# Issuing 32 intermediate stores from ScalarE in place of GpSimd

## The edit

The store that follows each copy of the `xq` and `xo` steps is issued by ScalarE itself, directly behind the copy and a wait for that copy's end; GpSimd's issues are taken out. Source, target, size, staging buffers and semaphores of the stores stay as they are.

```diff
@@ block.gpsimd @@
-            def store(n):
-                o, r = divmod(n, 16)
-                b, r = divmod(r, 8)
-                pool.wait_ge(free_act, free_count(SNO["xo" if o else "xq", b, r], "act"))
-                pool.dma_start((o_dram if o else s_dram)[r * P:(r + 1) * P, b * CW:(b + 1) * CW],
-                               stage_of(n)).then_inc(stored[stage_no(n)], 16)
-
...
-            at_step = {SNO["xo" if n >= 16 else "xq", n % 16 // 8, n % 8]: n for n in range(32)}
             for n in range(len(STEPS)):
                 if n in X_SQUARE:
                     rstd_of(("x", X_SQUARE[n]))
-                if n in at_step:
-                    store(at_step[n])
...
@@ block.scalar @@
                     nc.scalar.activation(stage_of(m), bank(n), ACT.Copy).then_inc(free_act, 1)
+                    act.wait_ge(free_act, free_count(n, "act"))
+                    act.dma_start((o_dram if kind == "xo" else s_dram)[t * P:(t + 1) * P, b * CW:(b + 1) * CW],
+                                  stage_of(m)).then_inc(stored[stage_no(m)], 16)
```

## What the kernel has to compute

```python
def memory_cross_attention(xn, memn, w_xq, w_xkv, w_xo):
    q = (xn @ w_xq).reshape(B, S, X_HEADS, X_HEAD_DIM)
    kv = memn @ w_xkv
    k = kv[..., :D_MODEL].reshape(B, N_MEM, X_HEADS, X_HEAD_DIM)
    v = kv[..., D_MODEL:].reshape(B, N_MEM, X_HEADS, X_HEAD_DIM)
    s = jnp.einsum('bshd,bmhd->bhsm', q, k) * (X_HEAD_DIM ** -0.5)
    p = jax.nn.softmax(s, axis=-1)
    o = jnp.einsum('bhsm,bmhd->bshd', p, v).reshape(B, S, D_MODEL)
    return o @ w_xo
```

## Where the time went without the edit

| | |
|---|---|
| time, median of 3 runs | 1327.31 us (1325.59 to 1327.61) |
| profiled execution: time, span | 1324.63 us, 1322.8 us |
| PE busy | 1279.7 us (97% of the span) |
| PE weight loads busy | 1076.0 us (81%) |
| VectorE (DVE) busy | 738.4 us (56%) |
| ScalarE (ACT) busy | 543.7 us (41%) |
| GpSimd (POOL) busy | 215.1 us (16%) |
| mean granted TensorE clock | 0.992 of full speed |

### Its profile

The page is one execution under the profiler, slowest core; times in us unless marked ns, Lnnn a source line. Parts: engine busy times, 40 slices in busy tenths (PEclk is TensorE's granted clock), DMA queues, the critical chain, the costliest instruction groups (busy, mean ns, idle before and its releaser), DMA issues.

```text
span 1322.8 us, 17023 instructions
## 1 busy us (share of the span) xinstructions
PE 1279.7 (97%) x6385; PEld 1076.0 (81%) x6385; DVE 738.4 (56%) x1117; ACT 543.7 (41%) x1030; POOL 215.1 (16%) x339
## 2 busy tenths in 40 slices
PE   6989999999999999999998999999999999999996
PEld 5888988778888888888876888888888888888885
DVE  4665241446442564454597666766666556555645
ACT  5776142332232553344463333333333334545431
POOL 1222000111000220002110000001555445000012
PEclk9999999999999999999998999999999999999998
DMA  6768121111132111112024555555455457897723
GB/s 238 258 238 304 56 64 33 38 43 49 61 131 80 48 34 48 64 49 96 34 79 169 192 195 184 200 188 191 148 175 181 152 190 242 270 344 240 231 86 116
DMA packets 75746, 189.70 MB, mean 143 GB/s; under 512 B 9440, under 2 KB 10000, under 8 KB 75664
## 3 DMA queue, kind: packets, MB, share of 16 engines
q1 hardware_dynamic: 64128, 151.35, 33.9%
q0 software_dynamic: 11488, 37.26, 7.6%
q10 hardware_dynamic: 48, 0.01, 0.0%
HBM read 137.20 MB, written 51.38 MB: 143 GB/s over the span
## 4 chain that ended last, share of the span: by engine, by line
PE 89%; DVE 4%; DMA 2%; ACT 2%; issue 1%; POOL 1%; DVEq 0%; SPq 0%; POOLq 0%; ACTq 0%
PE ps L1612 28%; PE ps L1614 28%; PE ps L1613 28%; PE ps L1637 2%; DMA tok<-in_x 1%; DVE w_lo L521 1%; ACT ps L837 1%; PE ps L1725 1%; ACT w_hi L512 0%; DMA wsT<-in_b_spatial 0%; DVE w_lo L1385 0%; POOL rstd L742 0%; PE ps L1699 0%; DMA raw<-in_w_xkv 0%; DMA score_weights<-stage_a 0%
## 5 line engine op out<-in xcount | busy, mean ns | idle before, releaser
L1612 PE MATMUL ps<-w_hi,act_hi 128*128 128x512 f32 (+1 forms) x704 | 273.4, 388 | 0.0
L1614 PE MATMUL ps<-w_hi,act_lo 128*128 128x512 f32 (+1 forms) x704 | 268.0, 381 | 0.0
L1613 PE MATMUL ps<-w_lo,act_hi 128*128 128x512 f32 (+1 forms) x704 | 267.6, 380 | 0.0
L1614 PEld LDWEIGHTS ps<-w_hi,act_lo 128*128 128x128 f32 x704 | 132.2, 188 | 25.5
L1612 PEld LDWEIGHTS ps<-w_hi,act_hi 128*128 128x128 f32 x704 | 132.3, 188 | 25.1 <-issue 1.5
L1613 PEld LDWEIGHTS ps<-w_lo,act_hi 128*128 128x128 f32 x704 | 132.4, 188 | 23.5
L1613 PE MATMUL ps<-act_lo,w_hi 128*128 128x512 f32 x384 | 149.4, 389 | 0.0
L1385 DVE TENSOR_TENSOR w_lo<-wraw,w_hi 128x512 fp32r<-128x512 f32 x132 | 98.4, 748 | 88.9 <-ACT w_hi L984 88.9
L1612 PE MATMUL ps<-sums_hi,w_hi 128*128 128x512 f32 x352 | 138.4, 393 | 6.4 <-ACT ffn L1036 3.9
L1614 PE MATMUL ps<-sums_hi,w_lo 128*128 128x512 f32 x352 | 137.9, 392 | 0.0
L984 ACT ACTIVATE w_hi<-wraw 128x512 fp32r<-128x512 f32 x132 | 82.6, 629 | 88.2 <-PE ps L1614 76.9
(11 more groups left out here) (241 smaller groups left out, 2176.4 us busy)
## 6 DMA issues: line engine op xcount, KB each, us to landing
wraw<-in_w_ffn_gu SPq DMA_DIRECT2D x44, 512.0 KB, 4.3
hidden_a<-ffn POOLq DMA_DIRECT2D x44, 256.0 KB, 2.8
hidden_s<-ffn POOLq DMA_DIRECT2D x44, 256.0 KB, 2.4
raw<-in_w_in SPq DMA_DIRECT2D x20, 512.0 KB, 3.9
wraw<-hidden_s SPq DMA_DIRECT2D x35, 256.0 KB, 3.4
raw<-in_w_xkv SPq DMA_DIRECT2D x16, 512.0 KB, 5.0
wraw<-down_sums SPq DMA_DIRECT2D x31, 256.0 KB, 4.8
wraw<-in_w_ffn_down SPq DMA_DIRECT2D x27, 256.0 KB, 4.2
```

Source lines behind the costliest of these rows:

```text
L1612: nc.tensor.matmul(out_, lh, rh, start=first, stop=False, skip_group_check=onto)
L1613: nc.tensor.matmul(out_, lh, rl, start=False, stop=False, skip_group_check=onto)
L1614: return nc.tensor.matmul(out_, ll, rh, start=False, stop=last, skip_group_check=onto)
```

## A guess before measuring

ScalarE and a nearly full TensorE bound the three store stretches, TensorE the end from 130 us. 5.5 us reaching TensorE, against a 0.85 us wait saved, gave about 5 us slower: 1332 us, between 1327 and 1338.

## Timing with the edit

New time over old: 1.006, so slower.

The changed kernel takes 1334.44 us (median of 5 runs, 1333.75 to 1335.12), the kernel before 1327.31 us in the same comparison (1324.35 to 1328.97): 7.1 us more, a ratio of 1.006 with a 95% interval of 1.0045 to 1.0074. The profiled execution took 1335.12 us, its span is 1333.4 us. That pair of executions differs by 10.5 us, more than the medians do, so positions in the two traces show where time goes and the medians show how much.

A forecast was written before the change was run, and what follows sets the result against it.

The forecast's parts named there:

- the direction and the mechanism: Three store stretches: ScalarE nearly full, lost time not got back on TensorE from 130 us; about 5 us slower, slower 0.68.
- The price of a store: ScalarE's stream, per store: 0.12 us forfeited by waiting, some 0.05 us to be seen, and the issue; about 0.5 us.
- What reaches TensorE: Three store stretches: bank slack and load waits hide a third to a half; 2, 1.5 and 2 us reach TensorE, 5.5 in all.
- ScalarE's delay, less its idle time: Three store stretches: 4, 4 and 8 us of cost, idle absorbs 0.76, 1.56 and 4.87; 3.2, 2.4 and 3.1 us left.
- holes of the first score stretch: First stretch, eight stores: of 3.2 us delay for ScalarE, some 2 us reach TensorE.
- holes of the second, less the wait for a landing: Second stretch, eight stores: of 2.4 us delay, 1.5 us reach TensorE; against it, a 0.85 us wait for a landing goes.
- holes of the output-weight stretch: Third stretch, sixteen stores: of 3.1 us delay for ScalarE, some 2 us reach TensorE.
- The wait for a store's landing: A split of the transposed input waited 0.85 us for a store's landing; ScalarE, coming later, will not wait.
- The opposite case: Both score stretches: earlier landings and row factors move input loads and transposes forward, bank slack hides issues; near 1324 us; faster 0.12.

## Review

### Why the prediction was right, and where its sizes were off

**The cause.** The change costs 7.1 us mainly because each of the 32 stores puts a hole into ScalarE's in-order stream: wait for the copy's end, issue for 0.33 us, then start again, 0.56 to 0.6 us in all, some 18 us for the 32. In the two score stretches others wait for what ScalarE does next. With the same issues moved behind ScalarE's next instruction the kernel took 1327.88 us beside 1333.28 us for the change and 1326.66 us for the kernel before: 5.4 of 6.6 us come back though nothing but the place of the wait and the issue differs. With GpSimd keeping the stores and ScalarE issuing a tiny transfer in the same place nothing came back (0.92% over before, of which its 4096 small rows are probably a part). The traces show the holes themselves: from its first copy to its last, the first score stretch took 12.8 us before, 16.3 us with the change and with the tiny transfers, and 12.7 us with the issues one instruction later.

**Right: the direction and the mechanism.** About 5 us of loss were forecast, because ScalarE was nearly full in the stretches with stores and the lost time would not be got back on TensorE. Behind the output-weight stretch the two traces run alike: 1183.9 us from there to the end before, 1184.6 us after.

**The price of a store: 0.5 us forecast, 0.56 to 0.6 us measured.** The issue was sized well from two early issues of ScalarE (0.28 and 0.32 us; measured 0.33). The missing part is the 0.09 to 0.10 us between the issue's end and the next instruction, which the sum left out.

**What reaches TensorE: near in two stretches, too little in the second, and two terms missing.** ScalarE's delay, less its idle time (3.2, 2.4 and 3.1 us were to be left), was to be hidden by a third to a half in PSUM slack and in the waits for loads. Along the chain of waits the pair of traces gives:

| term | forecast, us | in the two traces, us |
|---|---|---|
| holes of the first score stretch | 2 | 2.5 |
| holes of the second, less the wait for a landing | 1.5 less 0.5 | 2.5 |
| holes of the output-weight stretch | 2 | 1.5 |
| longer landing of an input tile's load | none | 1.85 |
| TensorE at its lower clock behind its pause | none | 1.5 |
| sum | 5 | 9.9 |

In the first stretch the chain leaves ScalarE before the last stores: SyncE's queue waits for a split and issues the load of an input tile 2.5 us late, and ScalarE's further lateness goes into its wait for that tile. In the output-weight stretch the chain runs over TensorE until 125 us, and 2 of ScalarE's 3.5 us are given back; with only those 16 stores on ScalarE the kernel lost 1.6 us. In the second score stretch nothing was hidden: 8.5 us of delay at its last copy were still 8.4 us at the next stretch's first, since ScalarE itself does the next things there that the others wait for, splits and squares of input tiles. The two traces lie further apart than the medians; by these the holes cost 5.4 us, close to the 5 us forecast.

**The wait for a store's landing did go, as forecast, but it was counted twice.** The transposed tile's 0.85 us became a wait of 0.53 us for ScalarE's own copy, and the two stores before it cost 0.25 us together (1.94 us from the first of the two copies to the tile before, 2.19 us after) in place of 1.1 us. But the 0.85 us are part of the 1.56 us of idle time that the sum had already let absorb the issues, so taking them off again made the forecast lower by about 0.5 us.

**The opposite case did not come.** It was that ScalarE's stores land sooner and GpSimd's row factors come earlier, so that the loads of the input move forward. From issue to landing the score weights' stores took 4.8 us in the median before and 4.4 us after, the output weights' 4.9 and 5.0 us. And one input tile that stands in the chain landed in 8.2 to 8.6 us in the four traces with score stores from ScalarE, against 6.3 to 7.0 us in the four with GpSimd's; TensorE's pause behind that load was 4.3 to 4.5 us against 2.2 to 2.9 us. The forecast had no term for this. With the lower clock behind the pause it may be the 1.2 us that remained when the holes were gone (interval 0.01% to 0.23%), but no kernel isolated it, and why the load lands later stays open.

**Wait or issue?** The prediction added the two. Apart, each is nearly free: the wait alone took 0.13 us a store and changed the time by 0.04% (−0.07% to 0.14%), the issue alone, under a running instruction, 0.12%. Together, one behind the other, they cost 0.6%: the wait brings ScalarE's queue to a stop at the copy's end, and then the issue has nothing to run under. The Trainium skill's page "Perfetto Trace Analysis" tells of two ways of waiting (sections "DVE / Act Engine Instruction" and "DMA Instruction — HWDGE"): a compute instruction is pushed into a wait queue and the sequencer goes on to the next, while a DMA instruction waits in the sequencer itself, which is free again when the descriptors are made. The traces agree on the second: an issue that has nothing left to wait for starts while the engine is at work (at 32.53 us, inside a split from 32.39 to 33.10 us, when the store stands one instruction later), and one that has leaves the engine empty until it is done. No run here shows the wait queue by itself.

### What to carry to other kernels

A DMA issue that depends on an engine's own last instruction should not stand directly behind it on that engine: here, placed one independent instruction later, the 32 issues cost 0.12% in place of 0.58%, but one that was placed too late delayed whoever waited for the buffer (4.27 us). Before moving an issue, look at which engine's stream the stretch hangs on: GpSimd, busy for 16% of the span, took 0.54 us for each of these issues, and freeing it of them brought no gain in any of these kernels. When reading a profile, take an engine's load from the spacing of its instructions, not from its busy share, which stayed at 41% here.

### What the runs showed of the hardware that was not expected

The granted TensorE clock fell to its lower level (1.2 of 2.4 GHz) behind pauses of TensorE of only 2.2 to 4.5 us. In the changed kernel TensorE stood idle for 4.43 us before 64.16 us; the windows behind it (length, busy us of PE, PEld, DVE, ACT and POOL, then the granted clock, DMA share and GB/s):

```profile
64.00:66.00 2.00, 1.84 (x12) 1.87 (x13) 1.21 (x3) 0.00 (x0) 0.00 (x0) 0.77 0.99 373
66.00:68.00 2.00, 2.00 (x11) 2.00 (x11) 0.00 (x0) 1.20 (x2) 0.00 (x0) 0.50 0.55 209
68.00:70.00 2.00, 2.00 (x18) 2.00 (x17) 1.24 (x2) 1.05 (x3) 0.00 (x0) 0.87 0.25 94
```

While the clock was low, 11 matmuls fitted into 2 us. The 24 products (128x256) of this step, from the start of the first to that of the last, took 4.29 us, against 2.82 us in the kernel before, where TensorE paused for 2.52 us and the clock stayed at 1.00. With the wait alone it paused for 2.85 us, with only the output weights' stores on ScalarE for 2.21 us, and in both the clock fell to 0.50. So the length of this one pause does not tell which way it goes; what decides it stays open.

The profiled execution of the kernel before was thus spared a slow piece that all the others show, 1.5 us of the 10.5 us by which the two traces differ. (It has one of its own, 0.50 from 18 to 20 us, where the changed kernel's clock stayed at 1.00, but the first copy of the first score stretch comes at 32.2 us in the one and 32.3 us in the other.) The clock is not the main cause of the loss: the kernel whose stores stand one instruction later met the same fall, 0.50 from 60 to 66 us, and took 5.4 us less than the changed one.
